# Which buffer holds the first pair's keys and values, and the order of three loads and splits, in a hybrid decoder layer

**Profiler page.** One profiled execution on the slowest core, in us unless ns is written; L12 is line 12 of the kernel. 1 busy time (PEld: TensorE's weight loads), 2 busy tenths in 40 slices (PEclk: granted clock), 3 DMA queues, 4 the chain that ended last, 5 costly groups with the idle time before them and its releaser, 6 DMA issues.

```text
span 689.3 us, 12198 instructions; the slowest of 8 cores (676.1 to 689.3 us)
## 1 busy us (share of the span) xinstructions
PE 606.6 (88%) x4846; PEld 553.6 (80%) x4846; DVE 485.7 (70%) x1021; ACT 295.4 (43%) x504; POOL 42.5 (6%) x64
## 2 busy tenths in 40 slices
PE   2799999969999999999967369999999679887995
PEld 2699999869899998898946237679999678776995
DVE  2889999898878637677874815445625569999883
ACT  4730101111111203866667525436513566776771
POOL 0000000000000011222103021120000000000000
PEclk9999999987898999999987669999999999998998
DMA  8706274423332445545449552633894969889940
GB/s 230 256 22 138 58 147 115 86 54 70 92 72 86 112 129 172 146 133 135 122 140 315 176 207 94 212 125 128 270 288 152 313 252 334 254 285 292 290 164 32
DMA packets 47352, 115.45 MB, mean 167 GB/s; under 512 B 10896, under 2 KB 20432, under 8 KB 47296
## 3 DMA queue, kind: packets, MB, share of 16 engines
q1 hardware_dynamic: 42816, 98.55, 47.1%
q0 software_dynamic: 4480, 16.12, 8.0%
HBM read 99.72 MB, written 12.84 MB: 163 GB/s over the span
## 4 chain that ended last, share of the span: by engine, by line
PE 56%; DVE 23%; issue 8%; ACT 6%; DMA 6%; SPq 1%; POOL 0%; DVEq 0%; ACTq 0%; POOLq 0%
PE ps L1626 22%; PE ps L1792 8%; PE ps L1768 7%; PE ps L1797 4%; DVE xc L1010 3%; DMA x_raw<-in_x 2%; PE ps L1853 2%; DVE xc L1382 2%; PE ps L1897 2%; DVE sums L1428 2%; PE ps L1716 1%; DVE ext_lo L1102 1%; DMA raw_h<-in_w 1%; PE ps L1876 1%; DVE hid_hl L1409 1%
## 5 line engine op out<-in xcount | busy, mean ns | idle before, releaser
L1626 PE MATMUL ps<-xg_hi,w_hi 128*128 128x344 f32 x528 | 119.8, 336 | 18.3 <-DVE w_lo L1102 12.9
L1626 PE MATMUL ps<-xg_lo,w_hi 128*128 128x344 f32 x528 | 115.7, 329 | 0.0
L1626 PE MATMUL ps<-xg_hi,w_lo 128*128 128x344 f32 x528 | 114.9, 327 | 0.0
L1626 PEld LDWEIGHTS ps<-xg_hi,w_hi 128*128 128x128 f32 x528 | 90.6, 197 | 27.7 <-DVE w_lo L1102 13.2
L1626 PEld LDWEIGHTS ps<-xg_lo,w_hi 128*128 128x128 f32 x528 | 92.3, 196 | 0.0
L1626 PEld LDWEIGHTS ps<-xg_hi,w_lo 128*128 128x128 f32 x528 | 91.8, 195 | 0.0
L757 ACT ACTIVATE w_hi<-w_raw 128x1024 fp32r<-128x1024 f32 x45 | 47.2, 1051 | 68.1 <-PE ps L1626 67.6
L1428 DVE TENSOR_REDUCE sums<-ps 128x132 f32<-128x264 f32 x64 | 27.5, 429 | 30.2 <-PE ps L1797 29.9
L1792 PE MATMUL ps<-h_hl,w_hi 128*128 128x264 f32 x200 | 31.3, 300 | 7.7 <-DVE w L1102 7.7
L1102 DVE TENSOR_TENSOR w_lo<-w_raw,w_hi 128x1024 fp32r<-128x1024 f32 x22 | 26.8, 1220 | 11.5 <-ACT w_hi L757 11.5
L894 ACT ACTIVATE yg<-ps 128x102 f32<-128x102 f32 (+1 forms) x6 | 1.5, 249 | 76.9 <-PE ps L1716 76.9
(11 more groups left out here) (338 smaller groups left out, 1172.3 us busy)
## 6 DMA issues: line engine op xcount, KB each, us to landing
w_raw<-in_w SPq DMA_DIRECT2D x86, 512.0 KB, 5.6
raw_h<-in_w SPq DMA_DIRECT2D x35, 512.0 KB, 5.9
out_keep<-stage SPq DMA_DIRECT2D x18, 514.0 KB, 5.5
x_raw<-in_x SPq DMA_DIRECT2D x8, 514.0 KB, 11.0
raw_s<-in_w SPq DMA_DIRECT2D x7, 512.0 KB, 6.2
lx<-out_keep POOLq DMA_DIRECT2D x6, 512.0 KB, 4.4
stage<-out_keep POOLq DMA_DIRECT2D x6, 512.0 KB, 5.6
kv<-out_keep POOLq DMA_DIRECT2D x6, 512.0 KB, 4.3
```

The costliest lines, as they stand in the source:

```text
L1626: mm = pe.matmul(set_piece(b, q), w[:, b, k], x[:, k, piece], start=(k == 0 and part == 0), stop=(k == KD - 1 and part == 2))
```

**Starting point.**

| what | number |
|---|---|
| median of 3 runs | 692.08 us (691.57 to 693.62) |
| the profiled execution | 691.41 us, span of its slowest core (core 2) 689.3 us; all cores 676.1 to 689.3 us |
| TensorE busy | 606.6 us, 88% of the span |
| VectorE, ScalarE, GpSimd busy | 485.7, 295.4, 42.5 us |
| 360 to 380 us | TensorE busy 13.12 of 20 us, granted clock 0.76, DMA share 0.99 at 313 GB/s |
| 380 to 400 us | TensorE busy 5.33 of 20 us, granted clock 0.67, DMA share 0.60 |
| 400 to 420 us | TensorE busy 18.33 of 20 us, granted clock 0.81, DMA share 0.32 |
| 420 to 440 us | TensorE busy 19.45 of 20 us, granted clock 1.00 |

**Task.**

```python
h = rms_norm(x, norm_pre_mix)
xa, u, q, k, v, gates = split(h @ w_in)              # one combined projection
ya = rglru_branch(xa, ...)                           # conv, gates, h_t = a_t h_{t-1} + b_t over the time axis
yb = s5_branch(u, ...)                               # complex diagonal scan, then GLU
yc = dilated_window_attention(q, k, v, cache_k, cache_v)   # 12 heads x 64, windows (128,1), (512,4), (2048,16)
g = sigmoid(gates)
x = x + rms_norm((g0 * (ya @ w_proj_a) + g1 * (yb @ w_proj_b) + g2 * (yc @ w_proj_c)) @ w_out)
x = x + rms_norm(relu(rms_norm(x) @ mlp_w1)**2 @ mlp_w2)
# also returned: last states, the keys and values of prompt and samples
```

**Change tried.** The pairs with an even number now use `stage` and those with an odd number `kv0`. So the item `tape_end` loads pair 0 and the item `lru_end`, which waits for the last scan, loads pair 1. The split of the own rows moves from behind own product 5 to behind own product 2. The caches' pieces 1 to 6 are loaded two by two at the first three RG-LRU tiles, not one by one at all six.

```diff
-_late(EARLY - 3, "lru_end", "h_parts")
+_late(2, "h_parts")
+_late(EARLY - 3, "lru_end")
...
-        kv = [kv0[:], stage[:, :, 0:T]]
+        kv = [stage[:, :, 0:T], kv0[:]]
...
                 elif name == "root":
                     if n + 2 < T_XA:
                         lru_load(n + 2)
-                    cache_load(n + 1)
+                    if n < T_XA // 2:
+                        cache_load(2 * n + 1)
+                        cache_load(2 * n + 2)
...
                 elif name == "tape_end":
...
-                    pair_load(1)
+                    pair_load(0)
...
                 elif name == "lru_end":
                     pool.wait_ge(lru_h, T_XA)
                     pool.wait_ge(lru_mm, 2 * T_XA)
-                    pair_load(0)
+                    pair_load(1)
```

**Outcome.** The kernel now needs 0.99% less time.

The kernel after took 685.37 us (median), the kernel before 691.91 us beside it. The ratio is 0.9901 (95% interval 0.9879 to 0.9923), so the change is worth 5.3 to 8.4 us. Every ratio here leaves out runs in a slower state of the chip, while the medians in microseconds include them, so the two need not agree to the last digit. The profiled execution took 684.50 us, and its slowest core is core 3; before it was core 2.

What follows compares the result with a forecast made beforehand. From 360 to 410 us the chain around TensorE holds it, chiefly the wait for far keys; 692.1 - 6.6 - 1 = 684.5 us, 685 with some lost to the late weight stream; range 681 to 689 us.

Steps and rivals of the forecast that it cites:

- the transfer's 4.11 us: Ahead of the first pair's scores: with pair 0 in the stage buffer, the far keys' 4.11 us wait for its transfer goes.
- GpSimd's order: Before the first far keys: GpSimd still waits for the last scan, requests pair 1 and mask (1.06 + 0.54 us), then gathers (1.79).
- the copy of the sample's new values: Before the value transposes: the copy, about 2.5 us sooner, ends just before they need its banks, so nothing new holds them.
- The split of the own rows: On ScalarE: moved behind product 2 into idle time near 357 us, it lets the last scan come about 2.5 us sooner.
- The cache pieces and the clock: Behind the tape: pieces out of the crowded DMA stretch and an earlier clock return together give about 1 us.
- the late weight stream: Some of the gain is lost to weights landing late, taking the forecast from 684.5 to 685 us.
- the first scores 6.6 us sooner: First pair's scores: transfer and split terms together start them 6.6 us sooner, near 395 us.
- The way to the other side: RG-LRU tiles: doubled cache pieces slow their loads, last scan 8 us later, pair 0 no sooner; 693 us; slower 0.04.

Runs made afterwards that it cites:

- the second profile of before: The kernel before, unchanged, run and profiled again beside the run with the exchange of buffers alone; 692.93 us.
- Four variants: The kernel after with buffers, split or cache pieces put back, or far keys gathered sooner; ratios to before 0.9981, 0.9939, 0.9872, 0.9895.

**Why the prediction was right in its total, and which of its terms missed.**

**The main cause is the exchange of the two buffers.** The first pair's keys and values no longer lie over the last RG-LRU tile's scan buffer. So GpSimd asks for them 6.7 us behind the last output of the tape (the 22 products over all tokens), and they land about 17 us before that scan ends. When GpSimd gathers the first far keys, it no longer waits for a transfer, only for its own order. From the scan's end to the first scores the kernel before took 8.6 us (median of the cores), the kernel after 4.4 us. With the exchange alone the time fell to 0.9926 of before (0.9890 to 0.9961), again with 4.4 us. With the exchange alone undone 9.3 us were back and the time stood at 0.9981 of before (0.9955 to 1.0008). The forecast priced this at the transfer's 4.11 us, read from the idle time before the gather; the measured gain in that place is 4.2 us, and 5.0 us against the second profile of before (9.4 us).

**GpSimd's order, forecast as what remains, does remain.** It still waits for the last scan before it reaches the gather. TensorE's wait for the first far keys fell from 11.2 to 7.1 us on the slowest cores and didn't vanish. With the gather moved ahead of that wait the scores started 2.8 us ahead of the scan's end. The forecast also had the copy of the sample's new values end just before the value transposes need its banks, so that it holds nothing. That held with 3.0 us to spare on the slowest core (the copy ended at 389.7 us, the transposes began at 392.7). With the gather moved, the copy became the next bound and held them for 3.65 us.

**The split of the own rows: 2.5 us forecast, 1.8 to 3.0 us measured.** The forecast took the whole of the split's time on ScalarE off the way to the last scan. On ScalarE it came out so: between the last square root and the ninth product's first weight split lay 2.4 us before and nothing after (medians of the cores), and 2.4 us again with the split alone put back. Counted from the tape's last output the scan came at 34.7 us after and at 36.5 and 37.7 us in two profiles of before. Less than 2.5 us is left against the first of these because the last tile's operation ahead of that square root ended at 19.7 us after and at 19.0 before; in the second profile of before it ended at 20.2. With the split alone put back the scan came at 36.7 us. The time then was 0.9939 of before (0.9918 to 0.9961), which overlaps the 0.9901 of the kernel after (0.9879 to 0.9923). It is clear of the 0.9872 (0.9845 to 0.9899) that the kernel with the cache pieces alone put back, and the split where the change has it, took on the same occasion; that distance, 0.67% or 4.6 us, is more than the trace shows for the split, and what makes up the rest isn't known.

**The cache pieces and the clock: 1 us forecast, none shown for either.** The step was that pieces out of the crowded stretch, and a clock that returns sooner, would save 1 us beside the two terms above. The DMA share in the 20 us behind the tape stayed at 0.94 against 0.93 and 0.96 in two profiles of before (medians of the cores), and TensorE's wait for raw weights there didn't fall: 7.3 us after, 5.5 and 7.8 us in those two profiles. With the pieces put back the time was 0.9872 of before, no worse than the 0.9901 of the whole change. The clock did return sooner: from 25 to 50 us behind the tape's last output the mean granted clock is 0.73 after and 0.61 and 0.66 before. But ahead of the first scores TensorE still waits 7.1 us for the far keys, so a faster TensorE gains nothing there. From the first scores to the end of the sample's scores, where a gain would have to show, it took 15.9 us after and 15.8 and 15.9 us before.

**The sum.** The forecast was 7.6 us less some 0.5 us lost to the late weight stream, 685 us in all; 685.37 us were measured. It had the first scores 6.6 us sooner: they start 39.1 us behind the tape's last output after, and 45.4 and 47.2 us in the two profiles of before, so 6.3 to 8.1 us sooner. The sample's scores end at 55.1 us after and at 61.6 and 63.1 us before, so 6.5 to 8.0 us sooner; with the exchange alone they end at 56.7 us, so most of this is the exchange, and the split is the rest. The step that failed is the 1 us beside them, and with it the cut for the late weight stream: with the exchange alone the stages behind the sample's scores took the same time as before, within 0.3 us each. The two are small and of opposite sign, and that they left the total where it was is luck. So is part of the closeness: in the eight profiles the tape's last output lies anywhere from 350.2 to 353.8 us (medians of the cores), in no order that the change explains. In the profile after it came 2.3 us sooner than in the first of before, and the part behind the sample's scores took 3.0 us longer.

**The way to the other side** was that doubled cache pieces would delay the RG-LRU tiles and the last scan by 8 us. The last scan came 1.8 us sooner instead, and with the pieces alone put back it came at 34.9 us against 34.7.

**What stays open:** two of the 3.0 us that the profile after took longer behind the sample's scores lie in the stage from the first merged rows (the sum of the three gated branches) to the first hidden rows (of the MLP). There the kernel after took 58.7 us against 56.7 us, with a granted clock of 0.86 and 0.89 in stretches that were at 1.00. Four variants profiled on one occasion show the like, and two kernels on another occasion, the kernel before among them, do not. The occasion alone lowers the clock of the kernel before, which ran on both: its mean granted clock was 0.930 to 0.936 in each of its 12 fastest runs on the first of these occasions, with 692.08 us at best, and 0.945 to 0.950 in each of 9 runs on the second, with 687.99 us at best. So the lower clock needs no change to the kernel. The variants beside it on the first occasion had 0.935 to 0.938, no less. That the change adds nothing in that stage isn't shown, since the kernel before was not profiled on the first occasion, nor the kernel after on the second.

**What to carry to other kernels.**

A transfer that waits for the last reader of a shared region should not be the one that the next stage needs first: give the region that is free soonest to the first user, and the one that is freed last to the second. Then look at the issuing engine's own order, because a wait for the second buffer in front of the first user's work keeps the rest of the delay (here TensorE still waited 7.1 us). Taking transfers out of a stretch in which the DMA engines are full pays only if what waits there comes sooner by it; read that from the wait, not from the share. Here the wait for raw weights stayed between its two values of before, and no time was gained.

**What was not expected of the hardware.**

GpSimd's gather and VectorE's operations stretch each other. In the kernel after two weight splits of the same shape stand one behind the other, the second beside the gather that runs from 388.65 to 390.46 us:

```profile
387.11 1.22 DVE L1105 TENSOR_TENSOR w<-w_raw,tail_hi 128x1024 bf16<-128x1024 f32 x1
...
388.58 2.96 DVE L1105 TENSOR_TENSOR w<-w_raw,w_hi 128x1024 bf16<-128x1024 f32 x1
```

The first takes 1.22 us, the second 2.96 us, longer by 1.74 us, which is nearly the gather's 1.80 us; the gather itself is no longer than in the kernel before (1.79 us). All eight cores show 2.96 or 2.97 us. The Trainium skill's page "SBUF — State Buffer", section "SBUF: two separate sides", calls the port pair that the two engines share an exclusive lock, held for the whole instruction by whichever starts first, be it a GpSimd operation or a VectorE operation with two inputs in SBUF, as this one. The stretching agrees with that. The order agrees only in part: by the records VectorE started 0.07 us ahead here and was still the one that waited. On one core of the run with the gather moved, VectorE was 0.24 us ahead, kept its 1.23 us, and the gather took 2.65 us. In the kernel after VectorE then waits for the first scores anyway (1.2 us on each core), so no cost shows; in the run with the gather moved, where the sample's scores began 1.0 us sooner and not the 2.6 us expected, the last scan came 1.5 us later.
